# Four-layer decoder trunk on eight cores: first SGU block opened in token halves with weights in column halves, and RG-LRU's first two norms moved into the feed-forward block before it

## The diff under test

In mix0, the two weight blocks of w_in are issued at once, without a wait between them, each in column halves with a semaphore of its own, in four DMAs a block. The first tile's norm is made in two halves of 256 tokens. PE makes all products of v's first column half, then those of its second half, then the first four of u, then turns the second x tile, then makes the rest of u; GELU of v goes straight into u's buffer. The second x tile's loads wait for v's weights, the turning of the third x tile moves behind the second product of the following tile, and the parameter rows are issued from ACT's queue. The samples' 4 x 4 matrices are made by one PE product and one masked DVE multiply, and the 24 small DMAs go away, in mix3 as well. In ffn0, the norms of mix1's first and second tile are both made (at steps 17 and 18), the squares of tiles 0, 1 and 2 too, and the barrier ahead of mix1 is left out. In mix1, the first gate products stand ahead of the first gate matrices of the recurrence. Job counts and semaphore targets are adapted; those lines are left out.

```diff
--- before.py
+++ after.py
@@ -592,22 +592,31 @@
...
             pool.memset(cst[:, i:i + 1], v).then_inc(s_const, 1)
-
-        pool_weights(1, 2)
-        pool.wait_ge(s_w[1], 32)
-        pool_weights(0, 1)
-        pool.wait_ge(s_w[0], 32)
+        pool.wait_ge(s_const, 8)
+        pool.affine_select(g_same, g_same, pattern=[[4, NSEQ]], compare_op=ALU.is_ge, fill=0.0, base=3,
+                           channel_multiplier=-1).then_inc(s_const, 1)
+        for k in (1, 0):
+            src = wblocks[k].rearrange("(kc p) f -> p kc f", p=128)
+            for half in range(2):
+                cols = slice(512 * half, 512 * half + 512)
+                for hh in range(2):
+                    pool.dma_start(out=W[:, k, 4 * hh:4 * hh + 4, cols],
+                                   in_=src[:, 4 * hh:4 * hh + 4, cols]).then_inc(s_w[k] if half else s_wh[k], 16)
+        pool_sgu(0, 0, 4)
         pool_weights(2, 3)
-        pool_sgu(0, 0, 8)
-
-        pool.wait_ge(a_full, A0["mix0"] + 54)
+        pool_sgu(0, 4, 8)
+
+        pool.wait_ge(a_full, A0["mix0"] + 55)
         pool.wait_ge(d_full, load_d(15))
         pool_weights(3, 4)
         pool_sgu(0, 8)
         pool_weights(4, 14)
-        begin(pool, "mix1")
         pool.wait_ge(s_rz, 1)
         for wt, nm in [(r_Wa, "w_a"), (r_Wx, "w_x")]:
             srcv = I[nm][0].rearrange("(c h2) i j -> h2 i c j", h2=2)
@@ -635,32 +644,19 @@
             begin(sp, st)
             for b, rows in blocks(0):
                 load_block(b, rows)
...
+            sp.wait_ge(s_w[1], 32)
+            for b, rows in blocks(1):
+                load_block(b, rows)
+        sp.dma_start(out=g_wsn[:], in_=I["w_s"][j].rearrange("g t s -> t g s")).then_inc(s_gw, 16)
         small(sp, g_bs[:].rearrange("p g t -> p (g t)"), I["b_s"][j].rearrange("g t -> (g t)").partition_broadcast(128),
-              s_gp)
-        sp.dma_start(out=g_wsn[:], in_=I["w_s"][j].rearrange("g t s -> t g s")).then_inc(s_gw, 16)
+              s_gb)
         if j > 0:
             begin(sp, st)
-        for g_ in range(8):
-            small(sp, g_w4[:, g_, :], I["w_s"][j, g_, 0:4, 0:4].rearrange("t s -> s t"), s_gw4)
-        if j == 0:
-            for b, rows in blocks(1):
-                load_block(b, rows)
-        sp.wait_ge(s_gw4, 128 * (j + 1))
-        sp.wait_ge(s_gz, j + 1)
-        for b_ in range(NSEQ):
-            sp.dma_start(out=g_wS32[4 * b_:4 * b_ + 4, :, 4 * b_:4 * b_ + 4], in_=g_w4[:]).then_inc(s_gwS, 16)
...
@@ -921,11 +920,11 @@
                     ff1(n + 1)
                 if l == 3 and n in (16, 17):
                     norm(M0["out"] + AHEAD[n], 512)
-                if l in (0, 2) and n == 18:
+                if l == 2 and n == 18:
 
                     norm(M0[NEXT[l]], 512)
-                if l == 1 and n in (17, 18):
-                    norm(M0["mix2"] + n - 17, 512)
+                if l < 2 and n in (17, 18):
+                    norm(M0[NEXT[l]] + n - 17, 512)
                 q, t = divmod(n, 5)
                 W2 = w_ready(wb0 + 2 * q + 1)
                 pe.wait_ge(s_h, 160 * l + 8 * n + 8)
@@ -945,7 +944,7 @@
                 out_proj(TILES[t][1], W2, f_hb[l][n % 2], 4, 8)
                 if chunk_at(l, n, 0) is not None:
                     prep_c(chunk_at(l, n, 0))
-            if l == 1:
...
@@ -991,30 +988,73 @@
...
+
+                pe.wait_ge(s_gw, 16 * (j + 1))
+                for hh in range(2):
+                    bk = Dr.fill()
+                    for j_ in range(4):
+                        ins = turn(bk, j_ * 128, g_wsn[:, 4 * hh + j_, :], 128, 128)
+                    ins.then_inc(d_full, 1)
+
+            def spatial_samples():
+
+                pe.wait_ge(d_free, D0[st] + (10 if j == 0 else 2))
+                bk = Dr.fill(4)
+                pe.matmul(ps[:64, bk, 0:32].rearrange("p (g t) -> p g t", g=8),
+                          lhsT=g_four, rhs=g_WmT[0:4, :, 0:4],
+                          start=True, stop=True).then_inc(d_full, 4)
+
+            def v_half(ch, hf):
+                bk = A.fill()
+                acc(ps[:, bk, :], [(g_xn[0][:, kc, 128 * ch:128 * ch + 128], W[:, 1, kc, hf * 512:(hf + 1) * 512])
+                                   for kc in range(8)], a_full)
+
+            def u_first(first, last):
+                for fc in range(first, last):
+                    bk = A.fill()
+                    acc(ps[:, bk, :], [(W[:, 0, kc, fc * 128:(fc + 1) * 128], g_xn[0][:, kc, :]) for kc in range(8)],
+                        a_full)
+
             if j == 0:
                 pe.wait_ge(s_const, NCONST)
-                load(0)
+                load_blocks([0, 1])
                 params()
-                norm(M0[st], 512)
-            pe.wait_ge(s_xn, M0[st] + 1)
-            v(0, 0)
-            pe.wait_ge(s_gw, 16 * (j + 1))
-            for hh in range(2):
-                bk = Dr.fill()
-                for j_ in range(4):
-                    ins = turn(bk, j_ * 128, g_wsn[:, 4 * hh + j_, :], 128, 128)
-                ins.then_inc(d_full, 1)
-            v(0, 1)
-            if j == 0:
+                load_blocks([2])
+                pe.wait_ge(s_sqh, 1)
+                bk = A.fill()
+                acc(ps[:, bk, :256], [(onesb[:, :], sq[:, c, 0:256]) for c in range(8)], a_full)
+                load_blocks([3])
+                pe.wait_ge(s_sq, 1)
+                bk = A.fill()
+                acc(ps[:, bk, :256], [(onesb[:, :], sq[:, c, 256:512]) for c in range(8)], a_full)
+                pe.wait_ge(s_wh[1], 32)
+                pe.wait_ge(s_xnh, 1)
+                v_half(0, 0)
+                v_half(1, 0)
+                pe.wait_ge(s_xn, 1)
+                v_half(2, 0)
+                v_half(3, 0)
+                w_ready(wb0 + 1)
+                for ch in range(4):
+                    v_half(ch, 1)
+                pe.wait_ge(s_wh[0], 32)
+                u_first(0, 4)
                 load(1)
-            v(0, 2)
-            v(0, 3)
-            if j > 0:
+                w_ready(wb0)
+                u_first(4, 8)
                 norm(M0[st] + 1, 512)
-            u(0)
-            if j == 0:
+                spatial()
+            else:
+                pe.wait_ge(s_xn, M0[st] + 1)
+                v(0, 0)
+                spatial()
+                v(0, 1)
+                v(0, 2)
+                v(0, 3)
                 norm(M0[st] + 1, 512)
-                load(2)
+                u(0)
+            spatial_samples()
             for t in range(3):
                 mix(t, 0)
                 mix(t, 1)
@@ -1023,6 +1063,8 @@
                 v(t + 1, 0)
                 mix(t, 2)
                 v(t + 1, 1)
+                if j == 0 and t == 0:
+                    load(2)
                 mix(t, 3)
                 v(t + 1, 2)
                 v(t + 1, 3)
...
@@ -1126,12 +1168,11 @@
                         ins.then_inc(ry_full, 1)
 
             p1(0, Wx, "x")
-            norm(M0[st] + 1, 512)
             p1(1, Wx, "x")
+            p1(0, Wg, "gate")
 
             pe.wait_ge(d_free, D0[st])
             r_part(0)
-            p1(0, Wg, "gate")
             i_part(0)
             for k in range(RG):
                 t, q = divmod(k, 4)
...
@@ -1485,12 +1529,12 @@
                     out_blocks(1)
                     act.wait_ge(d_free, ff2_job(l, 18))
                     norm_sq(*TILES[3])
-                if l in (0, 2) and n == 19:
+                if l == 2 and n == 19:
                     norm_rt(M0[NEXT[l]], 512)
-                if l == 1 and n in (18, 19):
-                    norm_rt(M0["mix2"] + n - 18, 512)
-
-                    act.wait_ge(d_free, ff2_job(1, n - 2))
+                if l < 2 and n in (18, 19):
+                    norm_rt(M0[NEXT[l]] + n - 18, 512)
+
+                    act.wait_ge(d_free, ff2_job(l, n - 2))
                     norm_sq(*TILES[n - 17])
...
                     act.activation(out=(g_u[:, fc, :w] if t < 4 else g_u4[:, fc, :]), in_=ps[:, bk, :w], func=AF.Gelu).then_inc(a_free, 1)
 
+            def sq_half(half):
+                act.wait_ge(a_free, A.k)
+                act.wait_ge(d_free, load_d(2 * half + 1))
+                cols = slice(256 * half, 256 * half + 256)
+                act.activation(out=sq[:, :, cols], in_=x[:, :, cols], func=AF.Square).then_inc(s_sq if half else s_sqh, 1)
+
+            def rt_half(half):
+                bk = A.take(act)
+                r_ = rs[0][:, 256 * half:256 * half + 256]
+                act.activation(out=r_, in_=ps[:, bk, :256], func=AF.Ln, scale=1.0 / D, bias=cst[:, 0:1]).then_inc(a_free, 1)
+                act.wait_ge(a_free, A.k)
+                act.activation(out=r_, in_=r_, func=AF.Exp, scale=-0.5).then_inc(s_rs if half else s_rsh, 1)
+
+            def gelu_half(ch, hf):
+                bk = A.take(act)
+                act.activation(out=g_u[:, 2 * ch + hf, :], in_=ps[:, bk, :], func=AF.Gelu).then_inc(a_free, 1)
+
+            def u_first(first, last):
```

(158 more changed lines are left out.)

22 lines of the change are left out of this document (11 added, 11 removed).

## The computation

```python
def rmsnorm(x, g):
    y = x * rsqrt(mean(x * x, -1) + EPS); return y * g
def chunk_sgu(h, w_in, sgu_g, w_s, b_s, w_out):        # D = 1024, chunks of 128 tokens, 8 heads
    u, v = split(gelu(h @ w_in), 2)
    v = rmsnorm(v, sgu_g)
    w = where(tril, w_s[:, :L, :L], 0)                  # L = min(T, 128); T = 4 for the samples
    mixed = einsum('gts,bcsgd->bctgd', w, v_in_chunks) + b_s
    return (u * mixed) @ w_out, v
def rglru_block(h, conv_buf, h0, ...):
    gate, xb = split(h @ w_in, 2); gate = gelu(gate)
    xc = conv_b + sum(x_ext[:, k:k+T] * conv_w[k] for k in range(4))
    r, i = sigmoid(blockdiag(xc, w_a) + b_a), sigmoid(blockdiag(xc, w_x) + b_x)
    a = exp(-8 * r * softplus(-lam)); b = sqrt(1 - a*a) * (i * xc)
    hs = linear_scan(a, b, h0); return (hs * gate) @ w_out, ...
# layers 0..3 mix with SGU, RG-LRU, S5, SGU:
#   x += mixer(rmsnorm(x, norm_mix[l]))
#   x += relu(rmsnorm(x, norm_ffn[l]) @ w_ff1)**2 @ w_ff2      # D_FF = 4096
# then y = rmsnorm(x, norm_f)
```

## Baseline

| | us |
|---|---|
| Median of 3 runs | 2985.46 (2983.35 to 3009.58) |
| The profiled execution's own time | 2986.25 |
| Span of the slowest core (core 5) | 2985.2 |
| Spans of the 8 cores | 2970.8 to 2985.2 |
| PE busy in the span | 2827.1 (95%) |
| DVE busy | 1476.6 (49%) |
| ACT busy | 1353.6 (45%) |
| Span 0 to 87 us: PE busy, ACT busy, DVE busy | 52.09, 33.78, 25.74 |
| Span 0 to 87 us: granted clock, DMA share, GB/s | 0.82, 0.88, 188 |
| Span 87 to 250 us: PE busy, granted clock | 160.15 of 163.00, 0.98 |
| Span 780 to 860 us (in mix1): PE busy, ACT busy, granted clock | 63.56, 76.11 of 80.00, 0.86 |

### One profiled run, no edit

The page is one execution under the profiler, slowest core; times in us unless marked ns, Lnnn a source line. Parts: engine busy times, 40 slices in busy tenths (PEclk is TensorE's granted clock), DMA queues, the critical chain, the costliest instruction groups (busy, mean ns, idle before and its releaser), DMA issues.

```text
span 2985.2 us, 48590 instructions; the slowest of 8 cores (2970.8 to 2985.2 us)
## 1 busy us (share of the span) xinstructions
PE 2827.1 (95%) x17779; PEld 1384.1 (46%) x17779; DVE 1476.6 (49%) x2743; ACT 1353.6 (45%) x2265; POOL 135.7 (5%) x209
## 2 busy tenths in 40 slices
PE   6899999999788899999999999999999999999997
PEld 3444444444233444444456544444444444444444
DVE  2564464744788735655579663212214663221225
ACT  3545343333899753343443225343345445334353
POOL 1000000000000000000003200000000000000000
PEclk8999999999889899999999999999999999999998
DMA  9115032242000333232035405113113014213003
GB/s 191 44 17 92 14 74 48 67 85 51 7 1 1 66 55 67 46 71 64 32 100 157 94 8 85 29 29 57 29 29 79 1 19 71 37 21 57 1 1 117
DMA packets 85485, 157.73 MB, mean 53 GB/s; under 512 B 20524, under 2 KB 29060, under 8 KB 83208
## 3 DMA queue, kind: packets, MB, share of 16 engines
q0 software_dynamic: 51680, 92.54, 19.0%
q1 hardware_dynamic: 33576, 62.09, 6.4%
HBM read 218.25 MB, written 28.88 MB: 83 GB/s over the span
## 4 chain that ended last, share of the span: by engine, by line
PE 81%; DVE 8%; issue 4%; ACT 3%; DMA 2%; DVEq 0%; POOL 0%; ACTq 0%; SPq 0%; POOLq 0%
PE ps L828 75%; PE ps L1196 2%; DMA W<-w_in_a 2%; DVE p_tab L1860 1%; PE ps L1239 1%; PE ps L1248 1%; PE ps L832 1%; DVE xc L2339 1%; DVE p_tt L1860 1%; DVE p_tab L1866 1%; DVE xn_l_t L1835 1%; PE ps L1210 1%; PE ps L986 0%; DVE p_tab L1863 0%; DVE xf L1835 0%
## 5 line engine op out<-in xcount | busy, mean ns | idle before, releaser
L828 PE MATMUL ps<-hb_l,W 128*128 128x512 bf16 (+1 forms) x5120 | 936.0, 343 | 22.5 <-DVE x L1847 18.4
L828 PE MATMUL ps<-xn_l_t,W 128*128 128x512 bf16 (+1 forms) x5120 | 939.5, 342 | 6.5 <-DVE xn_l_t L1835 3.8
L1847 DVE TENSOR_TENSOR x<-ps,x 128x512 f32<-128x512 f32 (+1 forms) x720 | 423.4, 597 | 1014.1 <-PE ps L828 1011.6
L1455 ACT ACTIVATE rl<-ps 128x512 f32<-128x512 f32 (+1 forms) x640 | 331.6, 518 | 936.8 <-PE ps L828 924.9
L828 PEld LDWEIGHTS ps<-hb_l,W 128*128 128x128 bf16 x5120 | 433.8, 98 | 511.3 <-issue 33.2
L828 PEld LDWEIGHTS ps<-xn_l_t,W 128*128 128x128 bf16 x5120 | 434.9, 98 | 493.4 <-issue 12.8
L1460 ACT ACTIVATE hb_l<-rl 128x512 bf16<-128x512 f32 (+1 forms) x640 | 355.5, 555 | 59.9 <-ACT rl L1455 1.5
L828 PE MATMUL ps<-xnT,W 128*128 128x512 bf16 (+1 forms) x1280 | 233.6, 343 | 8.6 <-ACT vg L1544 3.5
L1389 ACT ACTIVATE sq<-x 128x4096 bf16<-128x4096 f32 (+5 forms) x53 | 136.9, 2583 | 78.8 <-DVE x L1847 44.0
L828 PEld LDWEIGHTS ps<-xnT,W 128*128 128x128 bf16 x1280 | 108.5, 98 | 131.9 <-issue 13.0
L1835 DVE SCALAR_TENSOR_TENSOR xn_l_t<-x,gains,rs 128x512 bf16<-128x512 f32 (+1 forms) x152 | 87.5, 649 | 131.7 <-ACT rs L1403 131.7
(11 more groups left out here) (260 smaller groups left out, 2127.8 us busy)
## 6 DMA issues: line engine op xcount, KB each, us to landing
W<-w_ff POOLq DMA_DIRECT2D x64, 1024.0 KB, 13.7
xin<-xp SPq DMA_DIRECT2D x16, 512.0 KB, 7.4
W<-w_in_a POOLq DMA_DIRECT2D x8, 1024.0 KB, 14.2
t_scr<-p_tab SPq DMA_DIRECT2D x8, 1024.0 KB, 4.1
c_tab<-t_scr SPq DMA_DIRECT2D x8, 1024.0 KB, 5.6
y_p<-yo SPq DMA_DIRECT2D x16, 512.0 KB, 3.3
c_kc<-w_scr SPq DMA_DIRECT2D x8, 768.0 KB, 4.5
W<-w_out_a POOLq DMA_DIRECT2D x4, 1024.0 KB, 13.3
```

What stands on the lines that cost most here:

```text
L828: ins = pe.matmul(out, lhsT=l_, rhs=r_, start=(i == 0), stop=(i == n - 1))
L1455: act.activation(out=rl[:, :w], in_=ps[:, bk, :w], func=AF.Relu).then_inc(a_free, 1)
L1847: dve.tensor_tensor(x[:, oc, t0:t0 + w], ps[:, bk, :w], x[:, oc, t0:t0 + w], ALU.add).then_inc(d_free, 1)
```

## Forecast, written ahead of the run

The prediction took the weights to bound mix0's opening and ACT to bound mix1's first steps. Its sum was 2985.5 - 16.5 (opening) - 7 (mix1) = 2962 us, range 2951 to 2974.

## Measured

The kernel now needs 0.63% less time.

The changed kernel takes 2968.59 us (median of 12 runs; 2985.72 for the kernel before, also 12). The ratio is 0.9937, with a 95% interval of 0.9917 to 0.9957. The profiled execution took 2967.14 us. In the profiles the mean span of the eight cores goes from 2977.8 to 2961.7 us, 16.0 less; the slowest core is core 6 now and was core 5 before.

The account below looks back on a forecast made before the run.

Parts of the forecast that it names:

- The weights bound the opening; u's second half lands near 50 and the rest stands behind it.: Mix0 opening: weight landing sets the pace; u's second half lands near 50 us, with products, norm and scaling after it.
- The second tile's v products start near 69, 20 us sooner; less 3.7 for the third x tile, 16 to 17 stay.: Mix0: v products at 69 instead of 89.14 us; turning the third x tile later costs 3.7, leaving 16 to 17.
- The terms named for what stands behind the landing at 50: Mix0 after u's second half: 7 us u products, 2 norm sums, 3 Ln and Exp, 5.4 scaling.
- The 3 us of Ln and Exp: Mix0 opening: Ln and Exp counted as 3 us between norm sums and scaling, before the second tile's v products.
- In mix1 together 7.: Mix1: ACT bounds the first steps; net 1 from the first square, 3.6 from pieces, about 2.5 from gate products.
- The square of 3.60 us ahead of the first step: Mix1 start, ACT: this square goes away; it had only partly hidden behind PE's first products.
- PE's norm sum: Ahead of mix1's first step: PE pays the norm sum of 1.9 us earlier, set against the first square's removal.
- net 1: Mix1 start: gain of 1 us from removing the 3.60 us square, after PE pays its 1.9 us norm sum earlier.
- The gate products out of the way: Mix1: moving them brings the input gate's tanh, at 760.84 us before, forward by about 2.5 us.
- The pieces of the third tile's square: Mix1, ACT's first three steps: pieces of 1.47 us go away, 3.6 us together.
- The slower way: Mix0: 1 KB pieces halve the weight queue's rate, two blocks 26 us longer, ACT's third-tile work stalls PE; about 2990.

## Afterwards

### Why the prediction was right in the total and wrong in three of its steps

The forecast was 2962 us (2951 to 2974), a gain of 23.5 us; 2968.59 was measured, 17.1 less than before between the medians. The time lies inside the range, and the gain was overestimated by 6.4 us: 3.8 in the opening and 4.8 in mix1, against which stand 2.2 that no step of the forecast names.

**Main cause of the gain.** TensorE (PE) starts its real work in the first mixing stage (mix0) sooner and waits less in it. In the mean of the eight cores its products on v began at 34.9 us before and at 24.7 after, and those on the second token tile at 86.1 and 68.7. PE's rows on the slowest core before (core 5) and after (core 6):

```profile
35.44 4.98 PE L828 MATMUL ps<-W,xnT 128*128 128x512 bf16 x16 [8.63 <-DVE xnT L1835]
...
58.66 15.66 PE L828 MATMUL ps<-xnT,W 128*128 128x512 bf16 x64 [3.51 <-ACT vg L1544]
```

```profile
24.22 15.81 PE L824 MATMUL ps<-W,xnT 128*128 128x512 bf16 x64
39.88 7.07 PE L824 MATMUL ps<-xnT,W 128*128 128x512 bf16 x32
...
50.31 7.07 PE L824 MATMUL ps<-xnT,W 128*128 128x512 bf16 x32
```

Before, v waited 8.63 us for the norm of the whole first tile; after, it starts on the first token half and the first column half, and on core 6 no wait stands before u. The gain is read at ACT's first relu of the feed-forward block that follows, in the mean of the eight cores: 243.3 us before, 230.6 after, and 230.1 with the opening changed alone. At the end of RG-LRU's stage (mix1) the opening alone stood 12.5 us ahead of the kernel before, of 14.9 for the whole change. Three things are each needed for it. With u's weights issued only after v's had landed, the first relu came 8.9 us later than with the whole change; with row halves in place of column halves, 9.7 later; with v's products held until both token halves were normalised, 5.1 later. These do not add up to the gain, as they overlap: the first two both make u's weights late. And in the old order of products, issuing both blocks at once gave nothing (2.0 us worse on four cores, 4.8 on two others), since PE then waited for the second x tile and w_s (3.4 us on core 5), which share the DMA engines. The other parts of the opening (GpSimd's rms powers ahead of the issue of w_out, the parameter rows from ACT's queue, GELU of v straight into u's buffer, the samples' matrices by one product) were not taken apart, and what each is worth is open.

**"The weights bound the opening; u's second half lands near 50 and the rest stands behind it."** The landing was right: 50.0 us. The consequence was right only by coincidence. The chain of the slowest core after the change holds no weight wait; PE works from 22.57 us on and reaches the second half of u's products at 50.3, just as the weights come in. Holding v back by 4.8 us moved everything by 5.1, which a landing at 50 would have swallowed in large part had it been the bound. That the start of v on half a tile mattered was missing from the prediction, and so was the low clock: in the first 36 us core 5 had a granted clock of 0.70 before and 1.00 after (0.70 to 0.92 and 0.86 to 1.00 on the eight cores), and v's first 16 matmuls took it 4.98 us before, after 8.63 us in which it stood idle, and 4.11 after the change, where the next 16 took 3.62 before.

**"The second tile's v products start near 69, 20 us sooner; less 3.7 for the third x tile, 16 to 17 stay."** 68.31 was measured, and 16.6 us on the slowest cores at the first relu. The terms named for what stands behind the landing at 50 add to 67.4 and not to 69; 18.0 us were measured. The 3 us of Ln and Exp (60.48 to 61.89) are hidden: in their place stand 3.4 us (59.11 to 62.49) in which PE turns w_s and DVE masks the matrices made from it, ahead of the scaling in DVE's order. The step that failed is taking one core for all. The rows were those of the core with the latest opening, on which u's products also waited 3.5 us for ACT (0 to 2.7 on the others), behind GpSimd, which stood in a wait for weights with v's rms powers queued after it. The second tile's v products started at 86.1 in the mean before and not at 89, 17.4 us sooner after the change, and the mean gain at the first relu of the feed-forward block is 12.7 us. The metric takes the slowest core, but which one that is changes by other causes later on.

**"In mix1 together 7."** This is the term that was mis-sized most: 2.2 was measured (mean of eight cores), and 2.1 in the kernel before with this part alone (both first norms made inside the feed-forward block, no barrier, the first gate products earlier); in the three other kernels with this part the stretch from the first relu to mix1's last tile is 2.7 to 3.1 shorter than before. From PE's first product to its last tile mix1 became 4.6 shorter, and the feed-forward block ahead of it 2.4 longer. The pieces, on the slowest cores, counted from PE's first product of mix1, with the rows of core 5 before:

```profile
744.97 3.61 PE L828 MATMUL ps<-xnTb,W 128*128 128x512 bf16 x16 [0.57 <-issue]
...
748.90 1.06 ACT L1618 ACTIVATE xext<-ps 128x512 f32<-128x512 f32 x2
...
773.61 1.09 ACT L1618 ACTIVATE xext<-ps 128x512 f32<-128x512 f32 x2
...
788.88 1.08 ACT L1618 ACTIVATE xext<-ps 128x512 f32<-128x512 f32 x2
```

- The square of 3.60 us ahead of the first step was credited with about 2.9 us. It was hidden almost whole: ACT's first copy came 3.93 us after PE's first product with it and 3.71 without, for it needs that product anyway. It gave 0.2.
- PE's norm sum, moved ahead of the mark, was put at 1.9, and ffn0 became 2.4 us longer (1.7 with this part alone; 0.3 with the opening alone). With a gain of 0.2 against that, "net 1" was net minus 1.5 to 2.2. The barrier of all engines that is left out cost PE little: it idled 0.57 us ahead of mix1's first product with it and 0.20 without.
- The gate products out of the way were put at 2.5: the first input gate's tanh came 15.87 us after PE's first product before and 13.65 after, 2.2 of which 0.2 is the square's, so 2.0.
- The pieces of the third tile's square, which stood in ACT's first three steps, were put at 3.6; they are two of 1.47 and one of 1.04, 4.0 together. The second step gained 1.4 (its first copy went from 28.64 to 25.07, of which 2.2 was there already) and the third 0.8 (43.91 to 39.51), 2.2 together, and 0.2 more with the fourth: with ACT sooner, it began to wait for DVE, 0.62 us in each of these steps.

**The slower way** put 26 us on the column halves' 1 KB pieces. With row halves u's block landed only 2.3 us sooner (mean of eight cores), so they cost no more than that over both blocks.

What stays open: between mix1's last tile and the end the mean gain moves from 14.9 to 17.7 (in mix2) and back to 16.0, and the slowest core gained 17.1. So about 2 us of the measured gain belong to no step of the forecast. No experiment addressed this; it is of the size by which the cores differ from one execution to the next.

### What to carry to other kernels

When several transfers and a first chain of norms bound an opening, order the products so that each needs only the columns and rows that are in, and then issue early: early issue without the new order gave nothing, and the new order without early issue lost 8.9 of 12.7 us at the first relu of the following block. Credit work taken off an engine only where that engine's next instruction was not waiting for another one: here a 3.60 us square ahead of the critical step was worth 0.2. And read a stage's gain on all cores: the slowest core's rows overstated the opening by 4 us.

### What the runs showed of the hardware

- DMA queues share the engines, and a queue of small demand is stretched by a long one: with both weight blocks issued at once in the old order, a 512 KB block of x took up to 20.6 us to land on core 5, against 15.5 (18.7 to 20.8 and 11.2 to 15.5 on the eight cores). The Trainium skill, "DMA: Bandwidth & Descriptors", Queues, rings and completion order, says that each DMA engine goes round its queues packet by packet; the stretched x block agrees with that.
- The DMA share of a queue is no measure of its capacity. GpSimd's queue moved the same 92.54 MB in all eight profiles, and its packets took from 18.6% to 20.7% of the span of the slowest core: 19.0% before and 20.6% after, but 18.7% with the opening alone and 20.7% with the mix1 part alone, so the change did not set it. In two stretches of core 5 share and rate part as well (columns: length, PE, PEld, DVE, ACT, POOL busy with counts, clock, DMA share, GB/s; after the change):

```profile
0.00:36.00 36.00, 21.14 (x91) 13.05 (x92) 9.18 (x20) 13.13 (x19) 8.44 (x28) 1.00 1.00 180
36.00:60.00 24.00, 24.00 (x128) 12.85 (x127) 8.15 (x12) 16.89 (x25) 3.69 (x6) 1.00 1.04 234
```

  and before:

```profile
0.00:36.00 36.00, 11.99 (x44) 7.56 (x45) 8.64 (x13) 10.30 (x12) 5.03 (x21) 0.70 0.93 197
36.00:60.00 24.00, 20.49 (x108) 11.23 (x106) 6.75 (x10) 8.63 (x15) 2.65 (x4) 0.93 0.94 200
```

  In the first 36 us the share rises from 0.93 to 1.00 while the rate falls from 197 to 180 GB/s (196 to 231 on the eight cores before, 180 to 192 after, and 179 to 194 with nothing changed but the early issue); PE's busy time goes from 11.99 to 21.14 us in them, and its granted clock from 0.70 to 1.00.
